# Eight more weight blocks projected by seven products, and half as much dense work beside the attention heads

## The edit

The second gate block is projected by block products ahead of the heads, as the first is: 24 tiles of that kind in place of 16, and a third scratch tensor in DRAM. A turn of the heads has one dense tile, the third gate block, in sixteen pieces of 12 matmuls at the same places in the order. GpSimd loads the second gate block of the next turn at the end of a turn.

```diff
-N_PAIR, N_PROD = 16, 7
+N_PAIR, N_PROD, N_AHEAD = 24, 7, 3
-HI_FIRST = {0: (1,), 2: (4,), 3: (5,), 5: (8,)}
-HI_LAST = {0: (2,), 1: (3,), 3: (6,), 4: (7,)}
-LO_FIRST = {0: (1,), 2: (3,), 3: (5,), 5: (7,)}
-LO_NEXT = {2: (4,), 5: (8,)}
-LO_LAST = {0: (2,), 3: (6,)}
-FIRST_HALF = (0, 3, 5, 8, 11, 13, 16)
+SPLIT = {0: 1, 2: 2, 3: 3, 5: 4}
+SPLIT_LAST = {0: 1, 2: 2, 4: 3}
+FIRST_PIECE = (0, 3, 5, 8, 11, 13, 16)
...
-                at = (q % 2) * DM + (q // 2) * 256 + c0
+                at = (q % N_AHEAD) * DM + (q // N_AHEAD) * 256 + c0
...
                     if u == 3 and not last_turn:
                         pool.wait_ge(o_used, 6 * i + 2)
-                        z_load(i + 1)
+                        z_load(i + 1, 0)
                         pool.wait_ge(c_done, 6 * i + 2)
                         vc_load(i + 1)
+                    if u == 5 and not last_turn:
+                        z_load(i + 1, 1)
...
-            def z_out(i, b, mm):
+            def z_out(i, mm):
...
-                dense_tile(Q_H + 2 * i + b, D_H + 2 * i + b, mm)
+                dense_tile(Q_H + i, D_H + i, mm)
...
                     exps(i, u)
-                    if last_turn:
-                        if u == 3:
-                            z_out(i, 0, 1)
-                    elif u in (2, 5):
-                        z_out(i, u // 3, 0)
-                        z_out(i, u // 3, 1)
-                    else:
-                        quarters(HI_LAST[u])
...
+                else:
+                    z_out(i, 0)
+                    z_out(i, 1)
...
-            def half_quad(q, d, j, mm):
-
-                if mm == 0:
+            def piece(i, at):
+
+                q, d = Q_H + i, D_H + i
+                j, mm, c = at // 4, at // 2 % 2, at % 2
+                if mm == 0 and c == 0:
                     pe.wait_ge(lo_ready, 4 * q + j + 1)
-                if j == 0:
+                if j == 0 and c == 0:
                     wait(pe, acc_free, 2 * d + mm - 1)
-                for kk in range(4):
+                for kk in (2 * c, 2 * c + 1):
                     last = products(D[2 * mm:2 * mm + 2], j % 2, kk, mm, HH, HL, 4 * j + kk, j == 0 and kk == 0, j == 3 and kk == 3)
...
-                    half(steps[u])
+                    piece(i, steps[u])
                     if u < 6:
                         scores(n)
-                    half(steps[u] + 1)
-                    last_unit = n - 2 == 6 * N_TURN - 1
+                    piece(i, steps[u] + 1)
                     if n >= 2:
                         values(n - 2)
-                    for h in range(steps[u] + 2, steps[u + 1]):
-                        half(h)
+                    for at in range(steps[u] + 2, steps[u + 1]):
+                        piece(i, at)
```

More of the change, by code:

```diff
@@ L125, in looped @@
     own.ended(turns)
-Q_U, Q_Z, Q_MIX, Q_OA, Q_KV, Q_G, Q_P, Q_H, Q_OB = 0, 8, 16, 18, 26, 38, 39, 67, 83
-D_U, D_Z, D_MIX, D_OA, D_KV, D_G, D_H, D_OB = 0, 8, 16, 24, 32, 44, 45, 61
-Q_END = 91
+Q_U, Q_Z, Q_MIX, Q_OA, Q_KV, Q_G, Q_P, Q_H, Q_OB = 0, 8, 16, 18, 26, 38, 39, 81, 89
+D_U, D_Z, D_MIX, D_OA, D_KV, D_G, D_H, D_OB = 0, 8, 16, 24, 32, 44, 45, 53
+Q_END = 97
 P_0 = 4 * Q_P
-N_PAIR, N_PROD = 16, 7
+N_PAIR, N_PROD, N_AHEAD = 24, 7, 3
 assert P_0 + N_PAIR * N_PROD == 4 * Q_H
@@ L486, in build @@
         bd_scr = dram("bd_scr", (P, 513))
-        pair_scr = [dram("q_scr", (N_TURN, P, 2 * TP)), dram("z0_scr", (N_TURN, P, 2 * TP))]
+        pair_scr = [dram(f"{n}_scr", (N_TURN, P, 2 * TP)) for n in ("q", "z0", "z1")]
         ident = CON[:, C_ID:C_ID + P]
@@ L569, in build @@
         head_in = [sem(f"q_and_bias_in{i}") for i in range(2)]
-        zb_in = sem("z_first_in")
+        zb_in = [sem(f"z{br}_in") for br in range(2)]
         vg_in = sem("v_group_in")
@@ L738, in pair_store @@
                 sp.wait_ge(st_post, 2 * q + 2 - c)
-                sp.dma_start(pair_scr[q % 2][q // 2][:, TP * c:TP * c + TP], STG[c][:, 0:TP]).then_inc(st_out[c], 16)
+                sp.dma_start(pair_scr[q % N_AHEAD][q // N_AHEAD][:, TP * c:TP * c + TP], STG[c][:, 0:TP]).then_inc(st_out[c], 16)
             sp.wait_ge(lo_ready, 4 * Q_G + 1)
@@ L789, in heads @@
                 first = isinstance(i, int) and i == 0
-                for k in range(8):
+                for k in range(4):
                     if first and k == 0:
                         sp.wait_ge(lo_ready, P_0 + N_PROD * (N_PAIR - 1) + S_P7 + 1)
[L793 to L810, removed]
+                    load(Q_H + i, k, cols(w_b, k, N_AHEAD * DM + i * 256))
+                if first:
+                    sp.wait_ge(w_used, 4 * Q_H - 2)
+                    sp.wait_ge(s_bscr, 16 * (NH // 4))
+                    for c in range(2):
+                        sp.wait_ge(st_out[c], 16 * (N_PAIR - 1))
+                head_tables(i, 0)
+                head_tables(i, 1)
+                if first:
+                    pair_store(N_PAIR - 1, 1)
+                    pair_store(N_PAIR - 1, 0)
+                    for c in range(2):
+                        sp.wait_ge(st_out[c], 16 * N_PAIR)
             looped(sp, o, N_TURN, heads)
@@ L1035, in vc_load, with z_load @@
                 pool.dma_start(VCG[:, :], vs.rearrange("o n d -> (o n) d")).then_inc(vcg_in, 16)
-            def z_load(i):
-                at = pair_scr[1][bass.ds(i, 1)] if not isinstance(i, int) else pair_scr[1][i:i + 1]
-                pool.dma_start(ZB[:, 0, :, 0:TP], at.rearrange("o p (h n) -> (o p) h n", h=2)).then_inc(zb_in, 16)
+            def z_load(i, br):
+                scr = pair_scr[1 + br]
+                at = scr[bass.ds(i, 1)] if not isinstance(i, int) else scr[i:i + 1]
+                pool.dma_start(ZB[:, br, :, 0:TP], at.rearrange("o p (h n) -> (o p) h n", h=2)).then_inc(zb_in[br], 16)
             pool.wait_ge(w_used, 4 * Q_H - 2)
@@ L1045, in _ @@
             pool.wait_ge(st_out[1], 16 * (N_PAIR - 1))
-            z_load(0)
+            z_load(0, 0)
+            z_load(0, 1)
             pool.wait_ge(st_added, 5 * (N_PAIR - 1) + 4)
@@ L1054, in heads @@
                     n = 6 * i + u
+                    if u == 5 and not last_turn:
+                        pool.wait_ge(y_add, 4 * i + 2)
                     pool.wait_ge(r_ready, n + 1)
@@ L1373, in shaped @@
             def shaped(q):
-                return dict(func=ACT.Silu) if q % 2 else dict(func=ACT.Copy, scale=SCALE)
+                return dict(func=ACT.Silu) if q % N_AHEAD else dict(func=ACT.Copy, scale=SCALE)
             def pair_out(q, c):
@@ L1381, in pair_out @@
                 nc.scalar.activation(STG[c][:, at:TP], STG[c][:, at:TP], **shaped(q))
-                head = 2 * (q // 2) + c
-                to = SZD[:, 0, head, :] if q % 2 else QD[:, head, :]
+                head, br = 2 * (q // N_AHEAD) + c, q % N_AHEAD - 1
+                to = SZD[:, br, head, :] if br >= 0 else QD[:, head, :]
                 nc.scalar.activation(to, STG[c][:, TP:T], **shaped(q)).then_inc(st_post, 1)
@@ L1449, in turned @@
                         last.then_inc(pt_ready, 1)
-            def z_out(i, b, mm):
-                dense_tile(Q_H + 2 * i + b, D_H + 2 * i + b, mm)
+            def z_out(i, mm):
+                dense_tile(Q_H + i, D_H + i, mm)
                 wait(act, y_add, 4 * i)
                 for half in range(2):
-                    nc.scalar.activation(ZB[:, b + 1, mm, half * HT:(half + 1) * HT], D[2 * mm + half][:, 0:HT], ACT.Silu)
-                to = dyn(SZD[:, b + 1], 2 * i + mm).rearrange("p o b -> p (o b)")
+                    nc.scalar.activation(ZB[:, 2, mm, half * HT:(half + 1) * HT], D[2 * mm + half][:, 0:HT], ACT.Silu)
+                to = dyn(SZD[:, 2], 2 * i + mm).rearrange("p o b -> p (o b)")
                 nc.scalar.activation(to, D[2 * mm + 1][:, TP - HT:HT], ACT.Silu).then_inc(acc_free, 1)
@@ L1461, in heads @@
                 first, last_turn = isinstance(i, int) and i == 0, isinstance(i, int) and i == N_TURN - 1
-                def quarters(ks):
-                    for k in ks:
-                        hi(Q_H + 2 * i + k // 4, k % 4, FEWER)
+                splits = SPLIT_LAST if last_turn else SPLIT
                 for u in range(6):
@@ L1472, in heads @@
                         turned(i, u)
-                    quarters((u + 1,) if last_turn else HI_FIRST.get(u, ()))
+                    if u in splits:
+                        hi(Q_H + i + splits[u] // 4, splits[u] % 4, FEWER)
                     if u == 3:
@@ L1476, in heads @@
                         nc.scalar.activation(VGH[:, :, :, :], VG[:, :, 0:NT - 1, :], ACT.Copy).then_inc(vh_ready, 1)
-                        if last_turn:
-                            z_out(i, 0, 0)
                     exps(i, u)
-                    if last_turn:
-                        if u == 3:
-                            z_out(i, 0, 1)
-                    elif u in (2, 5):
-                        z_out(i, u // 3, 0)
-                        z_out(i, u // 3, 1)
-                    else:
```

(47 more changed lines are left out.)

## What the kernel has to compute

```python
proj = h @ w_in                       # 2048 x (2048 q + 3 * 2048 z + 48 gates)
q = proj[..., :D_ATT]                 # 16 heads of 128
z = proj[..., D_ATT:(1 + N_BRANCH) * D_ATT].reshape(B, T, N_BRANCH, N_HEADS, HEAD_DIM)
o = jnp.stack([o_cmp, o_slc, o_win], axis=2)
y = jnp.sum(gates[..., None] * o * jax.nn.silu(z), axis=2).reshape(B, T, D_ATT)
return y @ w_out
```

## Baseline

| what | before |
|---|---|
| time, median of 3 runs | 2445.9 us (2445.89 to 2447.25) |
| the profiled execution | 2445.32 us, span 2443.6 us |
| busy, share of the span | PE 97%, PEld 92%, DVE 45%, ACT 33%, POOL 15% |
| block products ahead of the heads | 1235.4 to 1568.0 us, 16 tiles |
| the heads | about 1568 to 2131 us, 8 turns |
| PE busy from 1650 to 1730 us | 79.83 of 80 us |
| mean granted TensorE clock | 0.992 of full speed |

### Profiler output for the unedited kernel

The page is one execution under the profiler, slowest core; times in us unless marked ns, Lnnn a source line. Parts: engine busy times, 40 slices in busy tenths (PEclk is TensorE's granted clock), DMA queues, the critical chain, the costliest instruction groups (busy, mean ns, idle before and its releaser), DMA issues.

```text
span 2443.6 us, 49161 instructions
## 1 busy us (share of the span) xinstructions
PE 2377.0 (97%) x20518; PEld 2241.0 (92%) x20518; DVE 1102.2 (45%) x1956; ACT 812.4 (33%) x1357; POOL 377.1 (15%) x509
## 2 busy tenths in 40 slices
PE   7999999999999999999989999999999999997997
PEld 6988889888899999999989999999999999967997
DVE  1236111221163353333677777655555555554333
ACT  1125221111242232111444444354445445432222
POOL 2002000691000000100210000022222222222000
PEclk9999999999999999999999999999999999999998
DMA  9986887576644436763454444533232323497322
GB/s 339 347 298 194 263 262 238 186 231 224 199 159 129 136 97 222 234 200 109 124 108 133 133 130 132 154 95 96 85 92 83 95 79 96 130 352 276 94 87 88
DMA packets 365379, 411.30 MB, mean 168 GB/s; under 512 B 21991, under 2 KB 321255, under 8 KB 362787
## 3 DMA queue, kind: packets, MB, share of 16 engines
q1 hardware_dynamic: 349538, 345.51, 45.3%
q0 software_dynamic: 15648, 62.97, 7.8%
HBM read 379.40 MB, written 51.08 MB: 176 GB/s over the span
## 4 chain that ended last, share of the span: by engine, by line
PE 90%; DVE 4%; DMA 2%; issue 1%; ACT 1%; SPq 0%; POOL 0%; ACTq 0%; DVEq 0%; POOLq 0%
PE acc L2440 57%; PE acc L2591 12%; PE work L2355 4%; PE work L2643 3%; PE work L2295 3%; PE out_acc L2679 2%; PE work L2664 1%; PE work L2716 1%; PE acc L2295 1%; PE work L2343 1%; PE acc L2729 1%; PE out_acc L2674 1%; PE work L2635 1%; PE work L2526 1%; DMA block<-in_w_in_b 0%
## 5 line engine op out<-in xcount | busy, mean ns | idle before, releaser
L2440 PE MATMUL acc<-h_hi,w_hi 128*128 128x260 f32 x3872 | 802.5, 288 | 7.3 <-issue 4.9
L2440 PE MATMUL acc<-h_hi,w_lo 128*128 128x260 f32 x3872 | 780.5, 283 | 0.0
L2440 PE MATMUL acc<-h_lo,w_hi 128*128 128x260 f32 x3872 | 779.2, 283 | 0.0
L2440 PEld LDWEIGHTS acc<-h_hi,w_hi 128*128 128x128 f32 x3872 | 596.2, 189 | 39.2 <-issue 37.6
L1551 DVE TENSOR_TENSOR w_lo<-raw,w_hi 128x1024 fp32r<-128x1024 f32 (+1 forms) x252 | 313.5, 1245 | 637.1 <-ACT w_hi L1130 637.0
L2440 PEld LDWEIGHTS acc<-h_hi,w_lo 128*128 128x128 f32 x3872 | 597.6, 189 | 0.0
L2440 PEld LDWEIGHTS acc<-h_lo,w_hi 128*128 128x128 f32 x3872 | 597.4, 189 | 0.0
L1130 ACT ACTIVATE w_hi<-raw 128x1024 fp32r<-128x1024 f32 (+1 forms) x252 | 264.7, 1051 | 827.2 <-PE acc L2440 814.4
L1884 DVE TENSOR_TENSOR block_lo<-block,block_hi 128x1024 fp32r<-128x1024 f32 x112 | 136.8, 1223 | 72.9 <-ACT block_hi L1371 72.6
L1371 ACT ACTIVATE block_hi<-block 128x1024 fp32r<-128x1024 f32 x112 | 118.3, 1057 | 136.1 <-DVE block L1919 43.5
L2591 PE MATMUL acc<-t_hi,block_hi 128*128 128x260 f32 x512 | 145.0, 283 | 2.2 <-DVE block_lo L1884 1.6
(11 more groups left out here) (392 smaller groups left out, 2810.3 us busy)
## 6 DMA issues: line engine op xcount, KB each, us to landing
ada<-in_w_ada SPq DMA_DIRECT2D x192, 512.0 KB, 4.8
raw<-in_w_in_a SPq DMA_DIRECT2D x64, 512.0 KB, 4.9
block<-in_w_in_b SPq DMA_DIRECT2D x64, 512.0 KB, 4.7
raw<-in_w_in_b SPq DMA_DIRECT2D x64, 512.0 KB, 4.1
raw<-in_w_kv SPq DMA_DIRECT2D x48, 512.0 KB, 3.6
raw<-in_w_out_a SPq DMA_DIRECT2D x32, 512.0 KB, 3.7
raw<-in_w_out_b SPq DMA_DIRECT2D x32, 512.0 KB, 3.5
pages_early<-in_cache_k_cmp SPq DMA_DIRECT2D x32, 256.0 KB, 4.3
```

The costliest lines, as they stand in the source:

```text
L2440: last = mm_(out[half][0:n, 0:HT], part[slot][:, kk, cols_], src[:, k, half * HT:(half + 1) * HT], start=(first and part is HI and src is ...
```

## Forecast, written ahead of the run

TensorE was taken to bound both stages; 17 to 21 us less work, minus 11 to 19 us of stalls, left 5 us or so. Predicted: 2440 us, 2426 to 2460 us in 8 cases of 10.

## Measured

The edit cost 0.56% of the run time.

The changed kernel takes 2460.57 us (median of 5 runs, 2458.1 to 2461.36) against 2445.9 us: 14.7 us slower, a ratio of 1.0056 with a 95% interval of 1.0045 to 1.0068. The profiled execution took 2459.74 us with a span of 2458.0 us, 14.4 us longer than that of before.

A forecast was written before the change was run, and what follows sets the result against it.

The forecast's parts named there:

- What TensorE's work saves: Heads lose 183 us of dense matmuls, block products ahead of them gain 166 us: net 17 us less, or 21 us.
- The wait at the end of a turn: End of each turn: TensorE stalls 1 to 2 us behind ScalarE's exponentials, table load, activations and copies of the transposed weights.
- The step that failed: Heads, eight turns: stalls of 1 to 2 us a turn and 3 us more in the last, 11 to 19 us in all.
- the usual 1 to 2 us and 3 us more: Last turn of the heads: the stall of every turn, plus 3 us where dense pieces no longer cover a softmax.
- strongest way to a slower end: Heads: softmax chain exceeds the shorter unit everywhere, each turn stalls 5 us, time 2466 us; no chance of its own given.

## Review

### Why the prediction was wrong

The prediction was 2440 us, a small gain on 2445.9 us; the kernel took 2460.6 us. The main cause of the loss is the cover that the change takes away: with half the dense work, a turn of the heads is no longer bound by TensorE alone, and about 35 us are lost over the eight turns to waits between the engines, more than the 21 us of TensorE's work that the products by seven save. Doubling the remaining dense matmuls, with all else of the change kept, brought the turn from 52.5 back to 71.3 us, 71.26 us before, for 23.0 us of matmuls: 18.8 us of them showed, and 4.2 us had been waits. Over the whole kernel, 184 us of matmuls added in this way cost 148.4 us in one run: about 35 us of them fell into the waits.

- **What TensorE's work saves: right.** The forecast took 183 us off the heads and put 166 us, or about 3.6 us less if the start of the stage is not repeated, into the block products; 17 to 21 us net. Eight tiles cost 163.0 us, 20.4 us each, and 8 x 23.0 = 184 us of dense matmuls left the heads: 21 us net.
- **The wait at the end of a turn: the mechanism was right.** The forecast was that TensorE would stand still there for 1 to 2 us, behind ScalarE. The exponentials, a table load of 1.28 us, the activations out of the accumulators and the copies follow one another on ScalarE, and TensorE waits. The first of the six units of a turn (one for each head and branch) is 1.40 us longer than its work asks, that is, than in the kernel before less the matmuls taken out; this is within the forecast. With a copy in place of silu, so that no table is loaded there, the unit fell by 0.97 us and the kernel from 2460.6 to 2454.9 us. The Trainium skill, in "ScalarE: Activation LUTs" under "What ACT_TABLE_LOAD costs", gives 1283 ns for the load and about 1380 ns of drain for each switch. The trace has the 1.28 us but no drain of that length: the last read of the exponentials' sums ended at 1934.93 us, the load began at 1934.94 and the first silu at 1936.23. The gain fits the load alone: with it left out the copies began 2.36 us after the start of the last exponential, in place of 3.31 us, and for 0.34 us of these ScalarE waited for the transpositions; 0.95 and 0.34 us together are 1.29 us.
- **The step that failed: that this was the only stall of a turn, so that eight turns would lose 11 to 19 us.** They lost 35 us: the heads became 148.7 us shorter where 184 us of matmuls had left them. Of it 25.4 us fall on the six middle turns, 2.7 us on the first and 6.9 us on the last (between the starts of turns in the two traces, less 23.0 us a turn).
- **What it left out: the order of VectorE's program.** In the third unit of a turn VectorE waits for the values of an earlier unit, weighs them (two operations of 0.69 us), makes the factors, and only then the low part of the transposed weights that the next scores wait for, although ScalarE's high part had been there for 1.6 us. That unit is 1.44 us too long, as much as the first. With only the weighing moved behind the low part it fell by 1.57 us, and the kernel from 2460.6 to 2450.4 us.
- **The rest.** The other four units are 0.3 to 0.5 us longer than their work asks, 1.4 us a turn. In the last three of these the eight score matmuls stand 2.39 us ahead of the next piece of dense work, 2.15 us in the kernel before; that TensorE waits there for parts of the transposed weights was read from the trace and not tried by itself. Nor was the last turn taken apart, which lost 6.9 us where the forecast allowed the usual 1 to 2 us and 3 us more.

The two waits are separate: with the copy in place of silu and the moved weighing together the kernel took 2444.9 us, 15.7 us less than the changed kernel (5.7 and 10.2 us alone), and 0.13% less than the kernel before (0.9978 to 0.9997). That kernel leaves the third silu out, so it shows the cause and is not a better kernel; the one that moves only the weighing computes everything and is still 0.13% slower than before (1.0003 to 1.0023).

The forecast's strongest way to a slower end, 5 us of stall a turn and 2466 us, was close in size: 4.2 us in a middle turn, and 4.4 us on average over the eight. That is in part luck, since its reason was another one: that the softmax is too long for the shorter unit everywhere. Of the 4.2 us 2.8 us lie in two units of the six, and VectorE's order in one of them stands in neither the forecast nor this rival; the latencies had been summed on ScalarE and GpSimd and not along VectorE's program.

TensorE's busy share hides part of this: in a middle turn it was busy for 49.56 of 52.50 us, 2.9 us idle, where 4.2 us were lost. Idle time counts only from the end of a matmul, 0.28 us after its start, while in a dense stretch of the kernel before the next one started after 0.12 us. The Trainium skill says of it, in "Trainium Kernel Development and Optimization" under "Performance Expectations", that matmul busy time is a bad measure of the distance to the limit because matmuls are pipelined; the trace agrees.

### What to carry to other kernels

Work that fills an engine between the steps of another chain is also the cover of that chain: before moving it to a cheaper place, take the cover out of each unit on paper, and lay the programs of all engines beside the shortened unit, each operation in its order, since an operation that only waited in the shade becomes the next bound. Compare unit by unit, by the starts of the same instruction in both traces, less the work taken out: the two units that were 1.4 us too long could be read so, and each had its own cause and its own remedy. A busy share near 95% does not say that an engine is the bound.

### What the runs showed of the hardware

Less work on TensorE made the whole kernel slower, in the one run that tried it. With half of the dense matmuls of the heads left out, the changed kernel went from 2460.6 to 2477.2 us, and the granted clock of the middle turns fell from 1.00 to between 0.88 and 0.90 on average. It was 0.55 in 3 us that followed 5.5 us with TensorE busy for 2.44 us, 0.95 in the 7 us behind these, and 1.00 later in the same turn, from 1873.4 to 1890.2 us. A turn grew from 52.5 us to between 53.3 and 55.7 us, for 11.5 us less work. In one turn taken apart, the four units with a clock of 0.81 to 0.85 were 4.4 us longer in all, and the two at 1.00 were 1.2 us shorter. The Trainium skill, in "TensorE: Matmul & The Clock Gate" under "Part 1: The HAM clock gate", says that the lower of two levels, 1.2 and 2.4 GHz, is the default and that activity releases the throttle; the trace agrees, with a clock that falls behind idle time and recovers in a busy stretch. In the changed kernel itself the clock was 1.00 in every turn, so it has no part in the measured loss.
